# A ring of 14 gathered-row buffers for 10, keys transposed on the host, and a program without loops

### What is the reference?

```python
def peer_ffn(xn, wq, keys, u, v):
    ...
        q = (xb @ wq).reshape(t, PEER_HEADS, 2, PEER_DHALF).astype(jnp.float32)
        sc = jnp.einsum('thkd,hknd->thkn', q, keys_f)
        sv, si = lax.top_k(sc, PEER_TOPK)
        ...
        ue = jnp.take(u, eidx, axis=0)
        ve = jnp.take(v, eidx, axis=0)
        act = jax.nn.gelu(jnp.einsum('tkd,td->tk', ue, xb))
        return jnp.einsum('tk,tkd->td', (gate * act).astype(xb.dtype), ve)

def reference(...):
    h = x
    for i in range(DEPTH):
        h = h + hybrid_mixer(rmsnorm(h, norm_mix_w[i]), ...)
        h = h + peer_ffn(rmsnorm(h, norm_ffn_w[i]), ...)
        gate = jax.nn.sigmoid(rmsnorm(h, norm_ple_w[i]) @ w_ple_gate[i])
        h = h + gate * (p[i] @ w_ple[i])
    return rmsnorm(h, final_norm_w)
```

### What does the change do?

The ring has 14 buffers of 4 KB per partition. Their room comes from the arena of scratch tiles, which has 8 instead of 12 units beside the inputs of the two convolutions; the tiles of the state-space scan, the scores and the normed rows lie over the inputs of the convolutions, once these are used. The keys are handed over already transposed, so the loading of `keys`, its 16 TensorE transposes and 4 ScalarE copies a turn are gone, and `keysT` is loaded directly, after a signal of the scan (`g_used`) and no longer after the output projection. All hardware loops are written out, so every wait is on a constant; the increments of the semaphore `held` behind waits are gone.

```diff
-    RING = 10
+    RING = 14
...
-        arena = sb("arena", [P, 12 * D + CONV_IN + XBC_IN])
+        arena = sb("arena", [P, 8 * D + CONV_IN + XBC_IN])
...
-        ys = region(4, [KT, T])
-        xc = region(6, [XT, T])
-        decay = region(9, [HG, P])
-        c_dec = region(10, [HG, P])
-        xdt = region(11, [HG, HD])
-        xdtd = arena[:, 11 * D + NW:12 * D].rearrange("p (a b) -> p a b", b=HD)
+        xc = region(4, [XT, T])
+        xdt = region(7, [HG, HD])
+        xdtd = arena[:, 7 * D + NW:8 * D].rearrange("p (a b) -> p a b", b=HD)
+
+        decay = region(8, [HG, P])
+        c_dec = region(9, [HG, P])
+        ys = arena[:, 8 * D + CONV_IN:10 * D + CONV_IN].rearrange("p (a b) -> p a b", a=KT)
...
-        xfn = region(12, [HB, D])
+        xfn = region(6, [HB, D])
-        keys = region(4, [J, P])
-        keysT = region(6, [J, P])
-        sc = [region(8, [J, KEYS]), region(14, [J, KEYS])]
-        sc2 = region(10, [HB * 4, KEYS])
-        cand2 = region(4, [PH, TOPK * TOPK])
-        hot = region(10, [SLOTS, TOPK])
+        keysT = region(4, [J, P])
+        sc = [region(8, [J, KEYS]), region(10, [J, KEYS])]
+        sc2 = region(12, [HB * 4, KEYS])
+        cand2 = region(2, [PH, TOPK * TOPK])
+        hot = region(8, [SLOTS, TOPK])
...
-                sp.wait_ge(out_used.sem, out_used.at(turn, 4))
-                sp.sem_inc(held, 1)
-                sp.dma_start(keys.rearrange("p q d -> p (q d)"), keys_v[layer * P:(layer + 1) * P, :]).then_inc(keys_in.sem, 16)
+                sp.wait_ge(g_used.sem, g_used.at(turn, 4))
+                sp.dma_start(keysT, peer_keys[layer]).then_inc(keys_in.sem, 16)
...
-            with g.Fori(0, 2 * HALVES) as bgt:
+            for bgt in range(2 * HALVES):
                 g.wait_ge(handed.sem, handed.at(bgt, 1))
-                g.sem_inc(held, 1)
...
-                    g.sem_inc(held, 1)
                     g.indirect_dma_start(
...
-                background("keys")
-                t.wait_ge(keys_in.sem, keys_in.at(turn, 16))
-                for i in range(J // 4):
-                    if i >= 2:
-                        t.wait_ge(keysT_cp.sem, keysT_cp.at(turn, i - 1))
-                    for m in range(4):
-                        mm = t.transpose((px, pm)[i % 2][:, m * P:(m + 1) * P], keys[:, i * 4 + m, :], ident[:, :])
-                    mm.then_inc(keysT_tr.sem, 1)
...
+        if name == "peer_keys":
+            a = a.reshape(a.shape[0], -1, a.shape[3], a.shape[4]).transpose(0, 3, 1, 2)
```

More of the change, by code:

```diff
@@ L43, in at, with __init__ @@
     def at(self, turn, n):
-        if isinstance(turn, int):
-            return min(turn, 2) * self.early + max(turn - 2, 0) * self.per_turn + n + self.head
-        return turn * self.per_turn + (2 * self.early - 2 * self.per_turn + n + self.head)
+        return min(turn, 2) * self.early + max(turn - 2, 0) * self.per_turn + n + self.head
 class Steps:
-    def __init__(self, per_round):
-        self.n, self.per_round = 0, per_round
+    def __init__(self):
+        self.n = 0
     def one(self):
@@ L215, in trunk @@
     mix_stages += [("post0", 5), ("post1", 5)] + [(f"out{i}.{b}", 4) for i in range(4) for b in range(HB)]
-    mix_stages += [("norm1.a", 5), ("norm1.b", 5), ("keys", 3), ("norm1.c", 4)]
+    mix_stages += [("norm1.a", 5), ("norm1.b", 5), ("norm1.c", 4)]
     mix_stages += [(f"q{i}.{m}", 3.0) for i in range(4) for m in range(TPU)] + [("score", 3), ("best", 8)]
@@ L321, in trunk @@
         tq = sb("tq", [P, 2, SLOTS], U32)
-        tqf = region(8, [2, SLOTS])
-        ei = region(9, [2, SLOTS])
-        eidx = arena[:, 8 * D + 2 * SLOTS:8 * D + 3 * SLOTS]
+        tqf = region(10, [2, SLOTS])
+        ei = region(11, [2, SLOTS])
+        eidx = arena[:, 10 * D + 2 * SLOTS:10 * D + 3 * SLOTS]
         idx_u = sb("idx_u", [P, HB, SLOTS], I32)
@@ L544, in _ @@
                 turn_barrier(sp, turn)
-            with sp.Fori(0, HALVES) as half:
+            for half in range(HALVES):
                 turn = half + HALVES
@@ L603, in _ @@
         def _(s):
[L604 removed]
+            own = Steps()
             def idle(stage):
@@ L633, in follow, with norm @@
                 return background
-            def norm(turn, half, n, name, background, between=None):
+            def norm(turn, half, n, name, background):
                 for b in range(HB):
@@ L644, in norm @@
                         m.then_inc(s_sca, own.one())
-                        s.wait_ge(s_sca, own.so_far(turn))
-                        s.sem_inc(held, 1)
+                        s.wait_ge(s_sca, own.n)
                 background(name + ".b")
@@ L649, in norm @@
                 s.activation(rstd[:, :], ss[:, :], ACT.Ln).then_inc(s_sca, own.one())
-                s.wait_ge(s_sca, own.so_far(turn))
+                s.wait_ge(s_sca, own.n)
                 s.activation(rstd[:, :], rstd[:, :], ACT.Exp, scale=-0.5).then_inc(rstds.sem, 1)
-                if between is not None:
-                    between()
                 background(name + ".c")
@@ L770, in mix @@
                 s.wait_ge(out_used.sem, out_used.at(turn, 4))
-                s.sem_inc(held, 1)
-                def keys_in_columns():
-                    background("keys")
[L775 to L778, removed]
                 def scores(i):
@@ L785, in scores @@
                     m.then_inc(score_cp.sem, 1)
-                norm(turn, half, n0 + 1, "norm1", background, between=keys_in_columns)
+                norm(turn, half, n0 + 1, "norm1", background)
                 for i in range(4):
@@ L847, in _ @@
             turn_barrier(s, 1)
-            before = own.n
-            with s.Fori(0, HALVES) as half:
+            for half in range(HALVES):
                 turn = half + HALVES
                 s.wait_ge(handed.sem, handed.at(turn - 1, 2))
-                s.sem_inc(held, 1)
                 background = follow("both", turn - 1)
@@ L904, in background @@
                             v.tensor_tensor(gl[:, b, :], act[:, b, :], act[:, b, :], ALU.mult).then_inc(s_vec, own.one())
-                            v.wait_ge(s_vec, own.so_far(turn))
+                            v.wait_ge(s_vec, own.n)
                             v.tensor_scalar(gl[:, b, :], gl[:, b, :], GELU_A, 1.0, ALU.mult, ALU.add).then_inc(s_vec, own.one())
-                            v.wait_ge(s_vec, own.so_far(turn))
+                            v.wait_ge(s_vec, own.n)
                             v.tensor_tensor(gl[:, b, :], gl[:, b, :], act[:, b, :], ALU.mult).then_inc(gelu_raw.sem, 1)
@@ L1159, in mix @@
                         v.max(out=sv[:, b, j, 0:8], in_=sc[b][:, j, :]).then_inc(s_vec, own.one())
-                    v.wait_ge(s_vec, own.so_far(turn))
-                    v.sem_inc(held, 1)
+                    v.wait_ge(s_vec, own.n)
                     for b, j in four:
@@ L1289, in _ @@
             turn_barrier(v, 1)
-            before = own.n
-            with v.Fori(0, HALVES) as half:
+            for half in range(HALVES):
                 turn = half + HALVES
@@ L1513, in scores @@
                     else:
-                        t.wait_ge(keysT_cp.sem, keysT_cp.at(turn, 4))
+                        t.wait_ge(keys_in.sem, keys_in.at(turn, 16))
                     for b in range(HB):
@@ L1578, in _ @@
             turn_barrier(t, 1)
-            with t.Fori(0, HALVES) as half:
+            for half in range(HALVES):
                 turn = half + HALVES
```

39 lines of the change are left out of this document (7 added, 32 removed).

### What did one profiled run look like?

The page is one execution under the profiler, slowest core; times in us unless marked ns, Lnnn a source line. Parts: engine busy times, 40 slices in busy tenths (PEclk is TensorE's granted clock), DMA queues, the critical chain, the costliest instruction groups (busy, mean ns, idle before and its releaser), DMA issues. The chain is left out here.

```text
span 4191.4 us, 31717 instructions
## 1 busy us (share of the span) xinstructions
PE 2553.4 (61%) x8324; PEld 1533.6 (37%) x8324; DVE 2991.3 (71%) x5309; ACT 455.4 (11%) x900; POOL 2463.9 (59%) x2057
## 2 busy tenths in 40 slices
PE   8877003885688548675678547676678631253486
PEld 7746002663345117542344116553244210011132
DVE  4424787667767888867677888866778878767754
ACT  1011001001111101001111011000111001000011
POOL 0000585446755675667666676666665667777764
PEclk9988556997789868887789968886789965566698
DMA  4311698788998899898998899897898888999995
GB/s 160 133 60 71 224 309 284 282 319 302 323 365 302 292 361 333 326 350 295 344 397 304 290 359 333 329 366 274 315 405 308 327 339 297 339 363 356 368 363 225
DMA packets 392731, 1267.38 MB, mean 302 GB/s; under 512 B 40656, under 2 KB 42080, under 8 KB 392032
## 3 DMA queue, kind: packets, MB, share of 16 engines
q0 software_dynamic: 294912, 1073.87, 70.3%
q1 hardware_dynamic: 97632, 191.42, 12.5%
HBM read 1263.05 MB, written 2.10 MB: 302 GB/s over the span
## 5 line engine op out<-in xcount | busy, mean ns | idle before, releaser
L597 POOL DMA_INDIRECT ring<-in_peer_u_dram,idx_c x1024 | 1306.8, 1276 | 1099.5 <-issue 734.5
L1334 PE MATMUL pv<-ring,diag 128*128 128x512 f32 x1792 | 1062.9, 729 | 882.3 <-DMA ring<-in_peer_v_dram,idx_c 790.8
L597 POOL DMA_INDIRECT ring<-in_peer_v_dram,idx_c x1024 | 1155.8, 1129 | 578.9 <-issue 281.8
L889 DVE SCALAR_TENSOR_TENSOR ring<-ring,xf 128x1024 f32<-128x1024 f32 x1024 | 1224.2, 1223 | 288.4 <-DMA ring<-in_peer_u_dram,idx_c 281.8
L1334 PEld LDWEIGHTS pv<-ring,diag 128*128 128x128 f32 x1792 | 370.3, 223 | 1490.2 <-DMA ring<-in_peer_v_dram,idx_c 828.6
L898 DVE SCALAR_TENSOR_TENSOR h<-ring,gl,h 128x1024 f32<-128x1024 f32 (+1 forms) x576 | 740.3, 1285 | 241.1 <-DMA ring<-in_peer_v_dram,idx_c 214.2
L1403 PE MATMUL pp<-xnT,wbuf 128*128 128x256 f32 x2816 | 641.2, 390 | 61.7 <-DVE arena L1053 43.8
L1403 PEld LDWEIGHTS pp<-xnT,wbuf 128*128 128x128 f32 x2816 | 553.1, 197 | 163.7 <-issue 77.6
L1349 PE MATMUL pp<-ident,arena 128*128 128x128 f32 x160 | 30.0, 366 | 402.4 <-DVE arena L945 402.4
L1495 PE MATMUL pp<-wbuf,arena 128*128 128x512 f32 x512 | 228.2, 604 | 3.9 <-DMA wbuf<-in_w_out_dram 3.9
L1536 PE MATMUL pp<-xnT,wbuf 128*128 128x256 f32 x1024 | 229.2, 380 | 1.1 <-ACT xnT L657 1.1
(11 more groups left out here) (215 smaller groups left out, 1963.4 us busy)
## 6 DMA issues: line engine op xcount, KB each, us to landing
wbuf<-in_w_in_dram SPq DMA_DIRECT2D x44, 2048.0 KB, 13.4
wbuf<-in_w_out_dram SPq DMA_DIRECT2D x16, 2048.0 KB, 12.2
wbuf<-in_peer_wq_dram SPq DMA_DIRECT2D x16, 2048.0 KB, 18.5
ring<-in_peer_u_dram,idx_c POOLq DMA_INDIRECT x1024, 6.4
ring<-in_peer_v_dram,idx_c POOLq DMA_INDIRECT x1024, 6.2
wbuf<-in_w_ple_gate_dram SPq DMA_DIRECT2D x6, 2048.0 KB, 24.8
arena<-in_peer_keys_dram SPq DMA_DIRECT2D x4, 1024.0 KB, 7.0
h<-in_x_dram SPq DMA_DIRECT2D x1, 2048.0 KB, 7.7
```

The costliest lines, as they stand in the source:

```text
L597: g.indirect_dma_start(out=ring[:, slot % RING, :], out_offset=None, in_=u_rows if who == "u" else v_rows, in_offset=bass.IndirectOffsetOn ...
L889: v.scalar_tensor_tensor(out=ring[:, slot % RING, :], in0=ring[:, slot % RING, :], scalar=1.0, in1=xf[:, b, :], op0=ALU.mult, op1=ALU.mult ...
L1334: mm = t.matmul(pv[:, n * NW:(n + 1) * NW], diag[:, q % 2, j, :], ring[:, slot % RING, n * NW:(n + 1) * NW], start=first, stop=last)
```

### How long did it take before?

| | before |
|---|---|
| time, median of 3 | 4153.47 us |
| profiled execution, its own time | 4193.16 us |
| its span | 4191.4 us |
| VectorE busy | 2991.3 us (71%) |
| TensorE busy, matmul | 2553.4 us (61%) |
| GpSimd busy | 2463.9 us (59%) |
| ScalarE busy | 455.4 us (11%) |
| moved by DMA | 1267.38 MB, mean 302 GB/s |
| of it by the gathers | 1073.87 MB |
| first gather starts at | 447.6 us |

### What happened to the run time?

The edit saved 5.2% of the run time.

The changed kernel takes 3947.05 us (median of 4 runs, 3930.41 to 3953.73) against 4156.7 us for the kernel before in the same comparison: a ratio of 0.9478, 95% interval 0.9439 to 0.9518. That is 210 us less, and inside the range that was forecast.

A forecast was written before the change was run, and what follows sets the result against it. The prediction took gathered rows to bound the kernel from about 450 us on, with neither DMA nor one engine always full. Half the bounds (135 to 165 us), 6 us for keys and at most 10 us for issue gave 4010 us, range 3880 to 4120.

The forecast's parts named there:

- That GpSimd is held up by a full ring: GpSimd gather queue: waits 662 us in all for ring buffers; four more buffers let it run ahead about 5 us.
- half of its bounds: Ring gain: half counted, about 135 to 165 us, because stalls elsewhere, with VectorE busy 2991 us, take some back.
- the upper bound of 600 us: GpSimd queue: up to 270 us of waits on dot products go, and most of the shorter ones, near 600 us.
- The size per wait: GpSimd's 54 waits on VectorE dot products, averaging 6 us: running ahead about 5 us removes up to 270 us.
- The forecast's second bound: DMA: 1267 MB, nearly all in 3700 us at about 335 GB/s; at 365 GB/s about 330 us less.
- The way to the other side: Gathers and program: DMA saturated at 0.9, rows land later, longer program costs fetches; about 4170 us, chance 0.05 for slower.
- The term for the keys: TensorE key transposes, 16 a turn at 0.37 us: exposed only in the first turn, 6 us.
- The term for the constants and the dropped increments: GpSimd issue, 0.3 us per gather: constants for register arithmetic and dropped increments shorten it, no more than 10 us.

### Why was the prediction right, and where single steps missed?

The main cause of the 210 us is the ring of 14 buffers for 10. Giving the changed kernel 10 buffers again and changing nothing else brought the time from 3947.05 to 4077.54 us. So 130 us, about three fifths of the gain, come from the four extra buffers. The host-transposed keys with the new arena are worth 51 us alone, and the written-out program without its increments 35 us alone (40 us with 14 buffers and the other parts in place).

**That GpSimd is held up by a full ring, and that a larger ring lets it run ahead, held.** The forecast took half of its bounds, 135 to 165 us, for the ring; 130 us were measured for it. That it was half rested on no row, so the close hit owes something to luck. In the changed kernel with 10, 12 and 14 buffers GpSimd waited 551, 458 and 396 us for a free one: the four buffers took 154 us of waits, and not nearly all of them, as the upper bound of 600 us had it. Why running ahead pays is seen in a stretch of the changed kernel (start, duration, engine, line, operation):

```profile
1521.21 1.22 DVE L847 SCALAR_TENSOR_TENSOR ring<-ring,xf 128x1024 f32<-128x1024 f32 x1
1521.26 1.99 POOL L573 DMA_INDIRECT ring<-in_peer_u_dram,idx_c  x1 [0.30 <-issue]
...
1522.36 1.22 DVE L847 SCALAR_TENSOR_TENSOR ring<-ring,xf 128x1024 f32<-128x1024 f32 x1
...
1523.50 1.22 DVE L847 SCALAR_TENSOR_TENSOR ring<-ring,xf 128x1024 f32<-128x1024 f32 x1
1523.55 1.98 POOL L573 DMA_INDIRECT ring<-in_peer_u_dram,idx_c  x1 [0.30 <-issue]
...
1530.51 5.09 DVE L991 SCALAR_TENSOR_TENSOR arena<-arena,paramsT 128x256 f32<-128x256 f32 x12
...
1532.11 0.94 POOL L573 DMA_INDIRECT ring<-in_peer_u_dram,idx_c  x1 [0.30 <-issue]
1533.36 0.94 POOL L573 DMA_INDIRECT ring<-in_peer_u_dram,idx_c  x1 [0.30 <-issue]
```

While VectorE does dot products back to back it uses a row every 1.15 us, and GpSimd brings one only every 2.29 us. Once VectorE is on the mixer (the row at 1530.51), GpSimd brings one every 1.25 us and VectorE uses none. Supply and demand alternate, so what can be saved up in one stretch for the next is bounded by the number of buffers: a run of dot products can start from up to 14 landed rows and not 10.

**The size per wait was told wrongly, though the sum came out.** The forecast shortened each of GpSimd's 54 waits on the dot products by 5 us. In the changed kernel 35 of them remain with the same mean (215.2 / 35 = 6.1 us, against 6.0 us before), and the changed kernel with 10 buffers has 69 with a mean of 4.6 us. More buffers made the waits fewer, not shorter. It looks as if many stretches of mixer work that outlast 10 rows do not outlast 14; this was not counted.

**The forecast's second bound, a DMA rate of 365 GB/s and so a gain of at most 330 us, was neither a ceiling nor rightly summed.** Going from 335 to 365 GB/s over 3700 us saves 3700 x (1 - 335 / 365) = 304 us. The kernel before already had a window of 100 us at 395 GB/s. Three windows of 100 us from the last part of the changed kernel (busy time by engine, granted clock, DMA share, GB/s):

```profile
3450.00:3550.00 100.00, 59.66 (x78) 18.70 (x77) 71.10 (x95) 6.39 (x20) 76.78 (x77) 0.70 1.02 402
3550.00:3650.00 100.00, 40.38 (x51) 12.78 (x49) 81.49 (x105) 3.83 (x12) 76.28 (x78) 0.64 1.03 408
3650.00:3750.00 100.00, 49.75 (x68) 16.88 (x68) 78.94 (x92) 6.00 (x19) 76.85 (x77) 0.71 1.02 401
```

They run at 401 to 408 GB/s, with a gather every 1.3 us: the pace of GpSimd's own 1.0 us and 0.3 us. The kernel with 10 buffers reaches 402 to 409 GB/s in its windows of the same work, with 77 to 79 gathers in 100 us. A longer ring does not raise the peak; it raises how often the kernel is near it. The mean from 430 us to the end, 325 GB/s before, is 347 GB/s in the changed kernel, still below the 365 GB/s of the bound, so the bound did not bite. The Trainium skill puts the DMA ceiling of the ports at 435 GB/s and the memory's limit for one core at about 358 GB/s, which is half of what it gives two cores that share a stack ("DMA: Bandwidth & Descriptors", section "Where 436 GB/s comes from"). These windows, fed from device memory by a program on this core alone, are well above the second figure and below the first; the measurement decides.

**The way to the other side, that more rows in flight only land later and that the longer program costs instruction fetches, did not come about.** A gather lands after 6.4 to 6.5 us, against 6.2 to 6.4 us before. The number in flight hardly rose (from 4.0 to about 4.4), and with 14 buffers and a wait that lets a gather start only once the one ten before it has landed the kernel took 3947.82 us, as without that wait. The written-out program took 35 us less by itself, and fewer instructions ran in it (26083 against 31717).

**The term for the keys, transposes exposed only in the first turn and worth 6 us, missed.** Its price came from the row of other transposes (366 ns); those of the keys took 364 ns on the mean, so no harm came of that. But the first turn gained nothing like it: its hand-over comes at 445.6 us with host-transposed keys and the new arena, and came at 446.2 us. Yet the two together give 51 us. The gain lies where the forecast saw cover, in the turns with gathers.

The waits of TensorE for the transposes themselves are too short to be all of it. In the kernel before they are, over the whole run (us in total, times, longest):

```profile
PE px L1505 <- ACT arena L777: 12.4, 4, 11.1
PE px L1505 <- DMA arena<-in_peer_keys_dram: 6.6, 1, 6.6
PE pm L1505 <- ACT arena L777: 0.5, 2, 0.2
```

That is 19.5 us, of which 12.6 us after the first turn, beside 13 us in which the 64 transposes of the run are worked off. A larger difference stands at a wait of VectorE in the state-space scan. The lines are from the kernel before, the kernel before written out, the kernel before with the new arena and host-transposed keys, and the changed kernel, in this order:

```profile
DVE state L1113 <- PE pp L1474: 146.2, 16, 15.4
DVE state L1079 <- PE pp L1427: 151.0, 16, 15.6
DVE state L1102 <- PE pp L1463: 95.7, 16, 10.7
DVE state L1068 <- PE pp L1416: 94.4, 14, 9.9
```

In all traces of kernels with the new arena and host-transposed keys (10, 12 or 14 buffers, with loops or without) this wait is 82 to 96 us (82 us in the one with the cap), at least 50 us less than in the two kernels without them. The fall lies after the first turn, whose part is 29 us in all of them. With the keys' own stage gone the background rows are spread a little differently: in the twelve stretches that end in this wait VectorE handles 84 rows and not 77. Whether this shift, the arena or the missing transposes shorten the wait was not tried one by one; it stays open.

**The term for the constants and the dropped increments, no more than 10 us, missed too.** Written out, the kernel before took 4127.31 us, 35 us less. The forecast looked for the gain in the issue time between gathers, and there nothing is to be had: 0.30 us in either form. What fell is GpSimd's wait for ring buffers, from 662 to 617 us, as the consumers freed them earlier. Which of the instructions left out (31717 ran before, 26083 when only written out) does this no run here shows; it stays open.

The forecast of 4010 us was 63 us too high. Its own terms, 135 to 165 us for the ring and 6 and 10 us for the rest, add up to 151 to 181 us and so to 3972 to 4002 us, not to 4010. The ring's term was 5 to 35 us too large, and the terms for the keys and the program form too small: 86 us where 16 had been counted. The misses went opposite ways and in part cancelled, which is luck.

### What carries over to other kernels?

When a producer waits for free buffers and its consumer waits for full ones in the same profile, and both are idle much of the span, supply and demand alternate; ask how many rows one side gets ahead, and try two more buffers before anything else: here 82 us for the first two and 49 us for the next. Count the transfers in flight before taking a ring to be short of them: here there were about 4 with 10 buffers as with 14, and a cap at 10, with the buffers left as they are, confirmed in one run that the new ones store landed rows. When a small part of a change gains more than its own work is worth, compare all waits of the busiest engine and not only those at the lines that were changed; here the largest difference stood at the scan. And run every part of a combined change alone before the gain is credited to one.

### What did the runs show of the hardware?

A gather's descriptors take GpSimd longer while VectorE does the dot products. In the changed kernel 1144 gathers took under 1.0 us and 496 over 1.5 us. Of the 491 gathers whose first 0.9 us fell wholly under dot products, 335 took over 1.5 us (median 1.96 us). Of the 100 that began so under the additions of `v` rows, which also read two fp32 operands of 128x1024 from on-chip memory, 27 did (median 0.94 us), and none of the 23 under the taps of the convolution (median 1.01 us). The kernel before shows the same: 302 of 440 and 29 of 107. Durations on GpSimd are rough, but the starts say the same: 2.29 us apart beside the dot products, 1.25 us apart later. This is an association in the traces; no run here isolated it, and what sets the dot products apart is open. The Trainium skill says in "SBUF — State Buffer", section "Who interferes with whom", that a VectorE instruction with two inputs from on-chip memory contends with a GpSimd instruction that reads it, and of `tensor_tensor` it infers that making descriptors, which needs the write side of the shared ports, is not held up. The gathers beside the additions agree with that inference (median 0.94 us), those beside the dot products (1.96 us) speak against carrying it over to them.

A trace of one execution also scatters more than the medians. The last turn's gathers, in which no keys are handled, lie between a first and a last start 791 us apart in the kernel before, 753 us with its loops and ten buffers but the new arena and host-transposed keys, and 753 us in the changed kernel. The profiled execution of the kernel before was 36 us longer than its median. So a difference of 20 or 30 us between two single traces is no evidence for a cause by itself; the wait in the scan was taken up because the traces of all eight kernels agree on it.
